# The first norm's root moved from the activation halves to the rotation tables and the evictions, in a decoder step on one core

**Profile.** One profiled execution on the slowest core, in us unless ns is written; L12 is line 12 of the kernel. 1 busy time (PEld: TensorE's weight loads), 2 busy tenths in 40 slices (PEclk: granted clock), 3 DMA queues, 4 the chain that ended last, 5 costly groups with the idle time before them and its releaser, 6 DMA issues.

```text
span 2972.8 us, 58204 instructions
## 1 busy us (share of the span) xinstructions
PE 2892.0 (97%) x23619; PEld 2761.5 (93%) x23619; DVE 1770.7 (60%) x2330; ACT 949.1 (32%) x1349; POOL 363.6 (12%) x149
## 2 busy tenths in 40 slices
PE   6999899999999998999999999999999999999998
PEld 5999499999877776998999999999999999999998
DVE  5555388699554443127777777777777743333344
ACT  4222322111244443224433333333333421212133
POOL 4333433333200001331000000000000000000000
PEclk8999999999999999999999999999999999999999
DMA  6223424333499998531333333332333253334332
GB/s 219 78 74 82 121 69 109 102 88 99 138 382 407 401 403 278 173 103 59 116 107 101 115 106 101 115 106 101 115 107 101 92 154 100 114 96 119 114 120 93
DMA packets 400475, 421.93 MB, mean 142 GB/s; under 512 B 12232, under 2 KB 351545, under 8 KB 398321
## 3 DMA queue, kind: packets, MB, share of 16 engines
q1 hardware_dynamic: 385829, 407.89, 41.9%
q10 hardware_dynamic: 12436, 7.62, 0.8%
q0 software_dynamic: 2048, 4.20, 0.5%
HBM read 384.83 MB, written 35.06 MB: 141 GB/s over the span
## 4 chain that ended last, share of the span: by engine, by line
PE 90%; DMA 4%; DVE 2%; SPq 1%; issue 1%; POOL 1%; ACT 1%; POOLq 0%; DVEq 0%; ACTq 0%
PE PS L1304 33%; PE PS L854 28%; PE PS L1334 19%; DMA kpage<-in_cache_k 3%; PE PS L1127 3%; PE PS L1154 1%; PE PS L1188 1%; PE PS L925 1%; PE PS L991 1%; POOL HL L784 1%; DMA raw<-in_w_in 1%; PE PS L1212 0%; PE PS L1148 0%; PE PS L1115 0%; PE PS L1168 0%
## 5 line engine op out<-in xcount | busy, mean ns | idle before, releaser
L1304 PE MATMUL PS<-MC,hl 128*128 128x288 f32 x7392 | 986.4, 296 | 6.7 <-DVE hl L2197 4.3
L1304 PEld LDWEIGHTS PS<-MC,hl 128*128 128x128 f32 x7392 | 984.7, 189 | 8.0 <-DVE hl L2197 4.5
L1334 PE MATMUL PS<-GHL,w2hl 128*128 128x288 f32 x4224 | 564.4, 296 | 4.4 <-DVE GHL L2391 4.4
L1334 PEld LDWEIGHTS PS<-GHL,w2hl 128*128 128x128 f32 x4224 | 563.3, 189 | 5.3 <-DVE GHL L2391 5.3
L854 PE MATMUL PS<-HH,wh 128*128 128x288 f32 (+1 forms) x2112 | 463.3, 301 | 12.7 <-DVE HL L1880 4.8
L854 PE MATMUL PS<-HH,wl 128*128 128x288 f32 (+1 forms) x2112 | 454.6, 297 | 0.0
L854 PE MATMUL PS<-HL,wh 128*128 128x288 f32 (+1 forms) x2112 | 454.6, 297 | 0.0
L1651 ACT ACTIVATE hl<-fraw 128x1024 fp32r<-128x1024 f32 x264 | 280.0, 1061 | 464.6 <-PE PS L1304 349.0
L777 POOL TENSOR_TENSOR wl<-raw,wh 128x2048 fp32r<-128x2048 f32 x66 | 303.6, 4601 | 596.3 <-ACT wh L1371 581.6
L2197 DVE TENSOR_TENSOR hl<-fraw,hl 128x1024 fp32r<-128x1024 f32 x264 | 327.1, 1239 | 76.5 <-ACT hl L1651 70.7
L854 PEld LDWEIGHTS PS<-HH,wh 128*128 128x128 f32 (+1 forms) x2112 | 340.0, 189 | 23.1 <-issue 9.7
(11 more groups left out here) (211 smaller groups left out, 2343.8 us busy)
## 6 DMA issues: line engine op xcount, KB each, us to landing
kpage<-in_cache_k SPq DMA_DIRECT2D x128, 512.0 KB, 7.5
vpage<-in_cache_v SPq DMA_DIRECT2D x128, 512.0 KB, 7.3
raw<-in_w_in SPq DMA_DIRECT2D x50, 1024.0 KB, 5.7
fraw<-in_w_gate SPq DMA_DIRECT2D x22, 2048.0 KB, 8.1
fraw<-in_w_up SPq DMA_DIRECT2D x22, 2048.0 KB, 8.1
w2raw<-in_w_down SPq DMA_DIRECT2D x64, 704.0 KB, 4.8
raw<-in_w_out SPq DMA_DIRECT2D x16, 1024.0 KB, 6.0
h_keep<-sg SPq DMA_DIRECT2D x22, 576.0 KB, 2.8
```

The source lines that it names most:

```text
L1304: last = nc.tensor.matmul(out, weights[:, w, k * P:(k + 1) * P], MC[i][:, h, k, :], start=(i in (0, 1, 3, 4) and k == 0 and w + h == 0), s ...
L1334: last = nc.tensor.matmul(pair(t)[:, n, :], w2hl[t % 2][:, w, f * P:(f + 1) * P], GHL[q % 2][:, h, f, n * HALF:(n + 1) * HALF], start=(f = ...
```

**Timings so far.**

- median of 3 runs: 2971.62 us (2960.81 to 2977.51)
- the profiled execution's own time: 2974.66 us
- its span: 2972.8 us
- busy: TensorE, weight loads, VectorE, ScalarE, GpSimd: 97%, 93%, 60%, 32%, 12%
- granted TensorE clock, mean: 0.99 of full speed
- chain that ended last: TensorE 90%, DMA 4%, VectorE 2%

**Task.**

```python
def rmsnorm(x, g):
    xf = x.astype(jnp.float32)
    y = xf * lax.rsqrt(jnp.mean(xf * xf, axis=-1, keepdims=True) + EPS)
    return (y * g.astype(jnp.float32)).astype(x.dtype)

def mix_inputs(h, w_in, pos):
    u = h @ w_in                       # 2048 x (1024 + 3*1024 + 2048 + 128 + 16)
    up, q, k, v, qi, ki, wi = jnp.split(u, offs, axis=-1)
    q, k, qi, ki = rope(q), rope(k), rope(qi), rope(ki)     # each per head of 128
    wi = wi * (IDX_HEADS ** -0.5)
    return up, q, k, v, qi, ki, wi

def block(x, pos, pool_prefix, attn_fn, ...):
    h = rmsnorm(x, g_mix)
    up, q, k, v, qi, ki, wi = mix_inputs(h, w_in, pos)
    y_pool, pool_state = pool_mixer(up, pool_prefix, pos, w_pool, s_pool)
    y_attn = attn_fn(q, k, v, qi, ki, wi)      # indexer picks top-k keys, then attention
    x = x + jnp.concatenate([y_pool, y_attn], axis=-1) @ w_out
    h2 = rmsnorm(x, g_ffn)
    x = x + (silu(h2 @ w_gate) * (h2 @ w_up)) @ w_down
    return x, k, v, ki, pool_state             # a last rmsnorm follows
```

**Patch.** The halves are made of x times gain, without the root, straight from `XT`: ScalarE writes all sixteen `HH`, VectorE all sixteen `HL`. `xn0` goes away. GpSimd keeps only the low halves of the weights. The root is spread by TensorE inside the second product, and VectorE multiplies it into the sine and cosine tables and keeps a copy in `rstd_a` (later `rstd_b`), by which the evictions of the head weights, the values and the pool inputs are multiplied. VectorE makes all twenty copies of the turned x, ScalarE only the squares. The first weight is loaded between the third and the fourth tile of x, the second after the last, the tables after that, and the gains go over ScalarE's queue and are turned ahead of x. The clearing of `pscore` moves behind the eviction of the head weights.

```diff
--- before
+++ after
@@ -262,8 +263,6 @@
         prob = in_m2("prob", [P, PAST + NS])
         assert in_m2.offset <= sscore_at
         arena = in_m.offset
-        in_m = Place(arena + 3 * NT * 4)
-        xn0 = in_m("xn0", [P, 4, NT])
         grow = at("grow", sscore_at + 5 * P * 4, [3 * KT + NPOOL, P])
         in_m = Place(arena)
         wiT = in_m("wiT", [IH, NT])
@@ -271,6 +270,8 @@
         pr = in_m("pr", [P, BLK_W])
         qis = in_m("qis", [P, DB, P])
         inew = in_m("inew", [P, 2, DT])
+        rstd_a = in_m("rstd_a", [P, NT])
+        assert in_m.offset <= nc.sbuf_top
         in_m = Place(arena)
         staterow = in_m("staterow", [DB * STATE, POOL_W])
         ust = in_m("ust", [NS, 2, P])
...
@@ -551,14 +542,8 @@
         @block.sync
         def _(sp):
             sp.dma_start(cst[:, 0:K_COS], const[:, 0:K_COS]).then_inc(ident_in, 16)
-            for t in range(5):
+            def x_tile(t):
                 sp.dma_start(xin[0:ROWS[t], t, :], x_rows[t]).then_inc(rows_in[t], 16)
-            sp.dma_start(cst[:, K_COS:], const[:, K_COS:]).then_inc(const_in, 16)
-            for n, g in enumerate((g_mix[0], g_ffn[0], g_final)):
-                sp.dma_start(grow[n * KT:(n + 1) * KT, :], g.rearrange("(k p) -> k p", p=P)).then_inc(gain_in, 16)
-            sp.dma_start(grow[3 * KT:3 * KT + NPOOL, :], s_pool[0].rearrange("(k p) -> k p", p=P)).then_inc(gain_in, 16)
-            sp.dma_start(pages[:, :], page_table.rearrange("(o b) n -> o (b n)", o=1)).then_inc(pages_in, 16)
-            sp.dma_start(pool_sample[0, :, 0:STATE - DT, :], state_pool[0, :, DT:STATE, :]).then_inc(state_out, 16)
 
             def slot(s, parity, src, first=False):
 
@@ -570,11 +555,17 @@
             def columns(w, c):
                 return w[:, :, c:c + P] if isinstance(c, int) else w[:, :, bass.ds(c, P)]
 
-            for s in (S_KI, S_WI):
-                slot(s, s % 2, columns(win_v, in_col(s)), first=True)
-
-            sp.wait_ge(x_copied_act, 10)
-            sp.wait_ge(x_copied_dve, 10)
+            for t in range(3):
+                x_tile(t)
+            slot(S_KI, 0, columns(win_v, in_col(S_KI)), first=True)
+            x_tile(3)
+            x_tile(4)
+            slot(S_WI, 1, columns(win_v, in_col(S_WI)), first=True)
+            sp.dma_start(cst[:, K_COS:], const[:, K_COS:]).then_inc(const_in, 16)
+            sp.dma_start(pages[:, :], page_table.rearrange("(o b) n -> o (b n)", o=1)).then_inc(pages_in, 16)
+            sp.dma_start(pool_sample[0, :, 0:STATE - DT, :], state_pool[0, :, DT:STATE, :]).then_inc(state_out, 16)
+
+            sp.wait_ge(x_copied, 20)
             sp.dma_start(x_keep, XT[:, :, :].rearrange("p k n -> p (k n)")).then_inc(x_kept, 16)
             numbers = {}
             for s in range(S_QI, S_K):
@@ -585,8 +576,7 @@
                     numbers[2 * (s - S_QI)] = index_pages(sp, 2 * (s - S_QI))
             sp.wait_ge(x_kept, 16)
 
-            for f in (KT - 4, KT - 1):
-                sp.wait_ge(*low_of(0, f))
+            sp.wait_ge(norm_low, KT)
             for k in range(4 * DB):
...
@@ -777,15 +767,7 @@
                 nc.gpsimd.tensor_tensor(wl[:, parity, :], raw[:, parity, :], wh[:, parity, :].bitcast(F32),
                                         ALU.subtract).then_inc(low_ready, 1)
 
-            def norm_lows(m):
-                for f in range(KT):
-                    if not by_dve(f):
-                        pool.wait_ge(norm_high, KT * m + f + 1)
-                        nc.gpsimd.tensor_tensor(HL[:, f, :], xn0[:, f % 4, :], HH[:, f, :].bitcast(F32), ALU.subtract
-                                                ).then_inc(norm_low[0], 1)
-
             low(0, 0)
-            norm_lows(0)
             low(1, 1)
             pool.wait_ge(pages_in, 16)
             numbers = {}
...
@@ -861,12 +842,15 @@
 
 
             pe.wait_ge(ident_in, 16)
+            pe.wait_ge(gain_in, 64)
+            nc.tensor.transpose(PS[:, 3, 0:3 * KT + NPOOL], grow[:, :], ident[0:3 * KT + NPOOL, 0:3 * KT + NPOOL]
+                                ).then_inc(gains_turned, 1)
             n = 0
             for t in range(5):
...
@@ -891,15 +875,6 @@
                                             spread_at(m)[0:ROWS[t], t, 0:ROWS[t]], start=True, stop=True)
                 last.then_inc(rstd_bcast, 1)
 
-
-            pe.wait_ge(gain_in, 64)
-
-            pe.wait_ge(row_squared, 5)
-            nc.tensor.transpose(PS[:, 3, 0:3 * KT + NPOOL], grow[:, :], ident[0:3 * KT + NPOOL, 0:3 * KT + NPOOL]
-                                ).then_inc(gains_turned, 1)
-            pe.wait_ge(x_copied_act, 10)
-            pe.wait_ge(x_copied_dve, 10)
-            spread_rstd(0)
 
             def turn(t, src):
 
@@ -926,8 +901,15 @@
                                             kiT[:, 0:(blk + 1) * P], start=True, stop=True)
                     last.then_inc(idx_scored, 1)
 
-            mm(S_KI, 0, 0, gate=lambda k: pe.wait_ge(*low_of(0, k)))
-            mm(S_WI, 1, 1, cols=(P - IH, P), rows=IH)
+            def first_root(k):
+
+                if k == 4:
+                    spread_rstd(0)
+
+            pe.wait_ge(x_copied, 20)
+            pe.wait_ge(row_squared, 5)
+            mm(S_KI, 0, 0, gate=lambda k: pe.wait_ge(norm_low, k + 1))
+            mm(S_WI, 1, 1, gate=first_root, cols=(P - IH, P), rows=IH)
             pe.wait_ge(roped, 1)
             turn(0, kiT[:, :])
...
@@ -1372,19 +1354,20 @@
 
 
 
+            for n, g in enumerate((g_mix[0], g_ffn[0], g_final)):
+                act.dma_start(grow[n * KT:(n + 1) * KT, :], g.rearrange("(k p) -> k p", p=P)).then_inc(gain_in, 16)
+            act.dma_start(grow[3 * KT:3 * KT + NPOOL, :], s_pool[0].rearrange("(k p) -> k p", p=P)).then_inc(gain_in, 16)
             act.wait_ge(dve_seq, 2)
-            for n in range(0, 20, 2):
-                t, f = n // 4, 4 * (n % 4)
-                if n % 4 == 0:
-                    act.wait_ge(rows_in[t], 16)
-                    if t:
-                        act.wait_ge(row_squared, t)
-                    nc.scalar.activation(PS[0:ROWS[t], 0:4, :].rearrange("p a n -> p (a n)"), xin[0:ROWS[t], t, :],
-                                         ACT.Square, accum_out=stats[0:ROWS[t], t:t + 1]).then_inc(row_squared, 1)
-                act.wait_ge(x_turned, n + 1)
-                nc.scalar.activation(XT[:, f:f + 4, t * P:t * P + ROWS[t]],
-                                     PS[:, 4 + n % 4, :].rearrange("p (j t) -> p j t", j=4)[:, :, 0:ROWS[t]],
-                                     ACT.Copy).then_inc(x_copied_act, 1)
+            nc.scalar.activation(stats[:, 6:7], stats[:, 5:6], ACT.Square)
+            act.wait_ge(gains_ready, 1)
+            for t in range(5):
+                act.wait_ge(rows_in[t], 16)
+                if t:
+                    act.wait_ge(row_squared, t)
+                nc.scalar.activation(PS[0:ROWS[t], 0:4, :].rearrange("p a n -> p (a n)"), xin[0:ROWS[t], t, :],
+                                     ACT.Square, accum_out=stats[0:ROWS[t], t:t + 1]).then_inc(row_squared, 1)
+                if t == 2:
+                    high(S_KI, 0, wait=False)
 
             def square(m, f):
 
@@ -1397,17 +1380,13 @@
                 act.wait_ge(inv_ready, m + 1)
                 nc.scalar.activation(stats[:, 0:5], stats[:, 0:5], ACT.Sqrt).then_inc(rstd_ready, 1)
 
-            def norm_highs(m):
-                for f in range(KT):
-                    act.wait_ge(xn_ready, KT * m + f + 1)
-                    nc.scalar.activation(HH[:, f, :], xn0[:, f % 4, :], ACT.Copy).then_inc(norm_high, 1)
-
+            act.wait_ge(x_copied, 20)
+            act.wait_ge(row_squared, 5)
+            for f in range(KT):
+                nc.scalar.activation(HH[:, f, :], XT[:, f, :], ACT.Copy, scale=gains[:, 0, f:f + 1]).then_inc(norm_high, 1)
+                if f == 11:
+                    high(S_WI, 1, wait=False)
             root(0)
-            high(0, 0, wait=False)
-            high(1, 1, wait=False)
-            act.wait_ge(x_copied_act, 10)
-            act.wait_ge(x_copied_dve, 10)
-            norm_highs(0)
 
             def rows_out(t):
...
@@ -1817,12 +1796,15 @@
             v = nc.vector
             link(v.memset(TT[:, :, 0:16], 0.0))
             link(v.memset(stats[:, :], 1.0))
-            for n in range(1, 20, 2):
+            dve.wait_ge(gains_turned, 1)
+            v.tensor_copy(gains[:, :, :].rearrange("p n k -> p (n k)")[:, 0:3 * KT + NPOOL],
+                          PS[:, 3, 0:3 * KT + NPOOL]).then_inc(gains_ready, 1)
+            for n in range(20):
                 t, f = n // 4, 4 * (n % 4)
                 dve.wait_ge(x_turned, n + 1)
                 v.tensor_copy(XT[:, f:f + 4, t * P:t * P + ROWS[t]],
                               PS[:, 4 + n % 4, :].rearrange("p (j t) -> p j t", j=4)[:, :, 0:ROWS[t]]
-                              ).then_inc(x_copied_dve, 1)
+                              ).then_inc(x_copied, 1)
 
...
@@ -1856,43 +1834,33 @@
```

(88 more changed lines are left out.)

**After the run.** Run time stayed within half a per cent, down by 0.36%.

| | before | after |
|---|---|---|
| median, in the same comparison (9 runs each) | 2972.88 us | 2963.87 us |
| the profiled execution's span | 2972.8 us | 2959.9 us |
| ratio after to before | | 0.9964, 95% interval 0.9946 to 0.9981 |
| GpSimd busy, instructions | 363.6 us, 149 | 345.7 us, 137 |
| VectorE busy, instructions | 1770.7 us, 2330 | 1773.1 us, 2340 |

The kernel became faster by 0.36%, with an interval of 0.19 to 0.54%: 9.0 us between the medians, 12.9 us between the two profiled spans.

The account below looks back on a forecast made before the run. TensorE's unbroken product stream was taken to bound the kernel from 53 us on. First product ending at 38 to 40.5 us, then 12.8 plus 1.4, ends near 54 instead of 67.9: 14 us saved, giving 2958 us, range 2950 to 2967.

Parts of the forecast that it names:

- one sum: Head of the kernel: second product ends near 54 us instead of 67.9, 14 us saved and carried to the end.
- the head is what can be moved: Before 53 us: the change can move only when TensorE's product stream starts; GpSimd's chain of waits runs before it.
- the stream keeps the lead: From 53 us on: TensorE's unbroken product stream carries the 14 us saved to the end.
- turned x would not come earlier: Start of the kernel: VectorE's twenty copies and weights sent among x leave turned x at about 22 us, against 21.6.
- the halves would pace the first product: First product: sixteen pairs 12 to 13 us, plus 2, plus up to 4; end at 38 to 40.5 us instead of 50.
- The disturbance by GpSimd: First product's halves: up to 4 us added where VectorE's last four low halves meet GpSimd's weight half.
- The half clock: First product, within strongest counter-case: slow feeding halves TensorE's clock, with VectorE at 1.23 us and late rotated key; 2969 us.
- The second product: After the first product: weight ready, starts at once, takes 12.8 us plus about 1.4 for ten root matmuls; ends near 54.

**Why the prediction was right, and where a term was off.**

The forecast was 2958 us in a range of 2950 to 2967, with near even odds between no change and faster by over 0.5%. The measured 2963.87 us lies in the range, and the gain of 0.36% under the half per cent. The forecast rests on one sum, the saving at the start of the third product (the third of the input products, the first query of the indexer), and that sum was a little too large: 14 us against 12.4. The medians moved by only 9.0 us, two thirds of the 13.6 forecast (from 2971.62 to 2958); that the result still lies in the range is owed to its width of 17 us.

**The main cause.** What was gained is the head of the kernel: the third product starts 12.4 us earlier (56.00 against 68.44 us), and the rest follows in one stream. Of this 6.5 us are an earlier first product, 2.4 its shorter length and 3.4 the wait before the second product, which is gone; the rest is in the second product. No part of the change gives it all.

The earlier start needs both the root out of the halves and the first weights loaded early. From turned x to the first product were 9.4 us before and 2.0 after. With everything of the change but the loads, the first weight's path (landing, high half, low half) ended at 30.7 us, and it stayed 9.5 us; this kernel kept 7.6 of the 12.4 us, because the halves of x were ahead of TensorE when the product started. With the loads alone moved it was 7.6 us: the root's path (squares, root, spread, scaled x, first halves) then ended last, and x was turned 4.0 us later, so nothing was gained (ratio 1.0009, 0.9992 to 1.0027). The two paths were not independent either: in the kernel before, ScalarE made the second weight's high half ahead of the first high half of x, which cost the root's path 1.8 us.

The shorter product and the lost wait are the pace and the order of the low halves. With GpSimd making twelve of the sixteen again and the rest of the change left in, the third product started at 64.39 us and no gain clear of the noise was left (ratio 0.9992, 0.9976 to 1.0008). And this handover needs the root out: with the root left in, VectorE spent 0.72 us on scaling and 0.67 on the low half of every tile, and the handover was worth 2.4 us instead of 7.3.

**That the head is what can be moved, and that the stream keeps the lead: right.** The lead was 12.4 us at the third product, 13.0 at the first key product, 12.8 at the down projection and 12.9 at the end of the profiled spans. The stream is not as unbroken as I had said: just before the first key product the chain of waits runs through a load of index keys (5.7 us before, 5.4 after), and the lead held across it. The evictions that gained a factor of the root and the tables multiplied by it cost nothing on the path.

**That turned x would not come earlier: right.** I said about 22 us, and it was 22.5, from 21.6 before. The fourth tile of x now lands behind a weight. How close the number came is in part luck of the execution: two other kernels with the same loads and the same copies by VectorE alone turned x at 23.6 and 24.6 us, and with the loads alone moved, where ScalarE shared the copies, it was 25.6 us.

**That the halves would pace the first product: right, but its end was put too early.** I took sixteen pairs at ScalarE's and VectorE's pace, 12 to 13 us, plus 2 us for ScalarE's half of the second weight, plus up to 4 us behind GpSimd, and put the end at 38 to 40.5 us. It was 41.2. The pairs were sized well: undisturbed, with the weight's high half made last, they took 12.67 us, VectorE at 0.74 us a tile (I had estimated 0.69) and not at the 1.23 measured beside GpSimd. ScalarE's weight half cost VectorE 0.86 us, less than the 2. The block behind GpSimd cost 3.87 us, nearly all of the 4 allowed. From the first high half at 22.60 us these three make 40.0 us for the last low half, and TensorE needed another 1.16 us for what was left of the product, a term that my sum did not have. My own terms at their largest add up to 41 us from turned x at 22, above the 40.5 that I gave as the upper end: I had counted the block at less than its size. The saving at the third product is therefore 12.4 us, not 14.

**The disturbance by GpSimd: right in size, and it set the end.** VectorE's thirteenth low half took 4.61 us instead of 0.74, until GpSimd's 4.60 us subtraction for the second weight was over. The Trainium skill ("SBUF — State Buffer", section "Who interferes with whom") says that a VectorE instruction with two SBUF inputs contends with a GpSimd instruction that reads SBUF, that the port pair they share is an exclusive lock, and that the order of issue decides who blocks; the trace agrees, with GpSimd issued at 32.59 us, VectorE at 33.21, and VectorE done 0.6 us after GpSimd's end at 37.19. TensorE had used up all other halves and waited 1.09 us for this one. With the weight's high half made four tiles later the block vanished from the halves (sixteen in 11.76 us), yet the way from turned x to the third product was only 1.3 us shorter, because the weight's own low half then came last.

**The half clock: real, but hidden.** TensorE had been idle for 2.75 us and was granted 1.2 GHz (0.50 in the profile) for the first 5.4 us of the product; its six matmuls for a tile took 1.44 us instead of 0.80. Eleven pairs of matmuls ran in that stretch, which take 2.9 us at the pace after it (0.27 us a pair), so it cost 2.5 us of work. But TensorE had made this good by 36.8 us and stood waiting for the thirteenth low half, which VectorE and GpSimd brought at 37.8 us without waiting for anything of TensorE. So the low halves set the end of the product, and by this trace a full clock would not have moved it; no run tested that. The half clock costs time where nothing else is late: with the weights loaded late, the halves were ahead, TensorE never waited inside the product, and the first product took 15.1 us where 96 matmuls at the full clock take 12.8.

**The second product: right.** It was to start as soon as the first ended, take 12.8 us and 1.4 for the ten matmuls that spread the root. It started at once, and from its start to the third product's were 14.85 us, the five transposes of the key (0.55 us) among them. The tables were ready at 47.3 us and the rotated key at 51.1, ahead of its use at 55.45.

**What stays open.** The medians differ by 9.0 us, the profiled spans by 12.9. The interval of the ratio, 0.19 to 0.54%, is 5.6 to 16 us and holds both, so the runs do not say whether the whole lead reaches the median. The profiled executions are not the middle ones: the one of the kernel before took 2974.66 us, 1.8 over its median, the one of the kernel after 2961.79, 2.1 under its own, and these two make up the 3.9 us. Turned x is one thing that moves between executions. A kernel with the same instructions up to that point turned it 2.1 us later than the profiled execution of the kernel after, so 12.4 us may be more than the usual lead.

**What to carry to other kernels.**

Before removing a cost from the head of a pipeline, look for a second path that ends at the same moment: here, with the root out but the weights late, the first product started no earlier (30.93 against 30.95 us). A load moved forward also takes its time from the loads behind it: with nothing else changed it turned x 4.0 us later and gained nothing. A factor that commutes with the product (a norm's root) is worth moving out of the operand's preparation less for its own arithmetic than because it frees the engine that can then do the rest at the pace TensorE needs. And when two things slow the same product, follow both to its end before adding or leaving out either: here the half clock's 2.5 us were hidden by the wait for one low half, and of that low half's 3.9 us only 1.3 could be won back, as the weight's low half was next in line.

**What the runs showed of the hardware that was not expected.**

Behind a weight load of 1 MB in pieces of 512 bytes (128 columns of float32) the issue of the next load on the same queue lasted long. A tile of x is 1 MB too, but in rows of 8 KB. In the kernel after, the issue that follows the weight's, a tile of x, lasted 7.75 us and the one after it came only at 11.42 us; before the change five tiles were issued by 4.07 us. The chain of waits of the kernel after:

```profile
2.76 0.82 SPq L553
...
3.62 7.75 SPq L546
...
11.42 9.06 DMA xin<-in_x_sample
```

The same issue lasted 7.8 to 8.4 us in every run with this order of loads, and a tile's 0.4 to 0.7 us where x went first. No run changed the size of the pieces alone. In the kernel after the last tile of x could be turned only at 20.5 us (it was 18.8 before), and in the other executions with this order x was turned anywhere from 22.5 to 25.6 us, against 21.4 to 21.6 with the old order.

Small operations on VectorE are held up by GpSimd too. The five operations on 128x128 that make the spread matrices took 1.06 us free, 3.98 us beside one of GpSimd's weight halves, and 5.8 us in the kernel with GpSimd's halves put back.
